# Whole-array products of the neighbouring delta batches moved into the slot between the two products of a level

### Which function is being tuned?

```python
def _gated_delta_scan(q, k, v, beta, g, s0):
    ...
    kb = k * beta[..., None]
    lower = jnp.einsum("nbhtd,nbhsd->nbhts", kb, k) * dec_strict
    rhs = jnp.concatenate([v * beta[..., None], kb * jnp.exp(gc)[..., None]], axis=-1)
    sol = lax.linalg.triangular_solve(
        lower + jnp.eye(CHUNK_A, dtype=lower.dtype), rhs,
        left_side=True, lower=True, unit_diagonal=True)
    u, w = sol[..., :dv], sol[..., dv:]
    a_intra = jnp.einsum("nbhtd,nbhsd->nbhts", q, k) * dec_incl
    ...
    def step(s, xs):
        qd, kd, uc, wc, ac, gl = xs
        v_new = uc - jnp.einsum("bhtk,bhkv->bhtv", wc, s)
        o = jnp.einsum("bhtk,bhkv->bhtv", qd, s) + jnp.einsum("bhts,bhsv->bhtv", ac, v_new)
        s = jnp.exp(gl)[..., None, None] * s + jnp.einsum("bhsk,bhsv->bhkv", kd, v_new)
        return s, o
```

### What was edited?

Only the order of TensorE's program changes, and with it the list of steps that numbers its semaphore. Every product that stood behind YT moves between W and Y: kk at level 0, qk at level 1, lt (and at of batch 0) at level 2, s behind o at level 3, and at behind W of level 4, next to tokk.

```diff
                     delta_W(b, 0)
                     if more:
                         delta_row(b + 1)
+                        delta_kk(b + 1)
                     delta_Y(b, 0)
-                    if more:
-                        delta_kk(b + 1)
                     delta_W(b, 1)
                     if b:
                         delta_wt(b - 1)
-                    delta_Y(b, 1)
-                    if b == 0:
+                    else:
                         delta_qk(0)
                     if more:
                         delta_qk(b + 1)
+                    delta_Y(b, 1)
                     delta_W(b, 2)
                     if b:
                         delta_u(b - 1)
-                    delta_Y(b, 2)
                     if more:
                         delta_lt(b + 1)
                     if b == 0:
                         delta_at(0)
+                    delta_Y(b, 2)
                     delta_W(b, 3)
                     if b:
                         delta_o(b - 1)
+                        delta_s(b - 1)
                     delta_Y(b, 3)
-                    if b:
-                        delta_s(b - 1)
+                    delta_W(b, 4)
                     if more:
                         delta_at(b + 1)
-                    delta_W(b, 4)
                     delta_tokk(b)
                     delta_Y(b, 4)
                     delta_tokv(b)
```

More of the change, by code:

```diff
@@ L375, in build_step @@
             + [s for b in rng(NB) for s in
[L376 to L381, removed]
+               [("W", b, 0)] + [x for x in [("row", b + 1), ("kk", b + 1)] if b + 1 < NB] + [("Y", b, 0), ("YT", b, 0)]
+               + [("W", b, 1)] + [("wt", b - 1)] * (b > 0) + [("qk", 0)] * (b == 0) + [("qk", b + 1)] * (b + 1 < NB) + [("Y", b, 1), ("YT", b, 1)]
+               + [("W", b, 2)] + [("u", b - 1)] * (b > 0) + [("lt", b + 1)] * (b + 1 < NB) + [("at", 0)] * (b == 0) + [("Y", b, 2), ("YT", b, 2)]
+               + [("W", b, 3)] + [x for x in [("o", b - 1), ("s", b - 1)] if b] + [("Y", b, 3), ("YT", b, 3)]
+               + [("W", b, 4)] + [("at", b + 1)] * (b + 1 < NB) + [("tokk", b), ("Y", b, 4), ("YT", b, 4), ("tokv", b),
+                                                                   ("W", b, 5), ("YT", b, 5)]]
             + [(x, NB - 1) for x in ("wt", "u", "o", "s")],
```

### What does the profiler show before the change?

The page is one execution under the profiler, slowest core; times in us unless marked ns, Lnnn a source line. Parts: engine busy times, 40 slices in busy tenths (PEclk is TensorE's granted clock), DMA queues, the critical chain, the costliest instruction groups (busy, mean ns, idle before and its releaser), DMA issues.

```text
span 1983.6 us, 27594 instructions
## 1 busy us (share of the span) xinstructions
PE 1796.7 (91%) x11653; PEld 1089.1 (55%) x11653; DVE 707.2 (36%) x1577; ACT 539.8 (27%) x1065; POOL 105.5 (5%) x158
## 2 busy tenths in 40 slices
PE   5989999999899979998889899998999999899886
PEld 3668865455555564443355687645555555644333
DVE  2565412473351132222235643117634211422222
ACT  3444321231350122111235433203224301212112
POOL 2012100001000010000000221000100000000000
PEclk8989999999999979999979999999999999799998
DMA  9324402303115317999772352122041233299990
GB/s 332 135 86 178 176 1 92 83 22 135 48 42 202 137 50 302 428 428 427 282 263 86 129 182 87 48 95 54 7 174 43 85 150 146 88 417 427 428 419 35
DMA packets 96106, 344.50 MB, mean 174 GB/s; under 512 B 21114, under 2 KB 23378, under 8 KB 83568
## 3 DMA queue, kind: packets, MB, share of 16 engines
q1 hardware_dynamic: 93040, 338.36, 44.2%
q0 software_dynamic: 2944, 4.39, 1.0%
HBM read 339.31 MB, written 3.41 MB: 173 GB/s over the span
## 4 chain that ended last, share of the span: by engine, by line
PE 77%; DVE 8%; ACT 7%; issue 3%; DMA 2%; DVEq 1%; SPq 1%; ACTq 0%; PEld 0%; PEldq 0%
PE PS L677 16%; PE PS L1416 11%; PE PS L1443 6%; PE PS L766 5%; PE PS L1319 4%; PE PS L684 4%; PE PS L660 3%; PE PS L1106 2%; PE PS L1220 2%; DMA ring<-in_ada_w_dram 2%; PE PS L1304 2%; PE PS L880 2%; PE PS L893 2%; PE PS L1362 2%; PE PS L725 2%
## 5 line engine op out<-in xcount | busy, mean ns | idle before, releaser
L677 PE MATMUL PS<-hT,ring 128*128 128x384 f32 x1216 | 408.5, 491 | 16.4 <-DVE arena L2298 6.4
L1471 ACT ACTIVATE arena<-PS 128x256 f32<-128x256 f32 (+8 forms) x466 | 201.6, 444 | 587.3 <-PE PS L660 203.5
L677 PEld LDWEIGHTS PS<-hT,ring 128*128 128x128 f32 x1216 | 229.5, 191 | 179.9 <-issue 16.4
L766 PE MATMUL PS<-hT,ring 128*128 128x384 f32 x384 | 134.9, 509 | 3.6 <-ACT hT L1502 3.6
L1416 PE MATMUL PS<-arena 128*48 128x512 f32 x512 | 127.1, 592 | 0.0
L1416 PE MATMUL PS<-ring,arena 128*48 128x512 f32 x512 | 126.9, 592 | 0.0
L1443 PE MATMUL PS<-ring,arena 128*48 128x512 f32 x416 | 99.5, 621 | 10.3 <-issue 10.3
L766 PEld LDWEIGHTS PS<-hT,ring 128*128 128x128 f32 x384 | 75.9, 200 | 56.0 <-issue 8.6
L2421 DVE TENSOR_TENSOR hT<-hT,PS 48x512 f32<-48x512 f32 x32 | 33.8, 1057 | 196.7 <-ACT hT L1800 196.7
L1319 PE MATMUL PS<-arena,ring 128*128 128x384 f32 x256 | 85.1, 487 | 2.7 <-DVE arena L2320 2.7
L684 PE MATMUL PS<-ring,hT 128*128 128x512 f32 x192 | 83.2, 593 | 0.5 <-issue 0.5
(11 more groups left out here) (318 smaller groups left out, 2392.9 us busy)
## 6 DMA issues: line engine op xcount, KB each, us to landing
ring<-in_w_in_dram SPq DMA_DIRECT2D x26, 2048.0 KB, 9.3
ring<-in_w_expert_down_dram SPq DMA_DIRECT2D x26, 2048.0 KB, 14.3
ring<-in_ada_w_dram SPq DMA_DIRECT2D x24, 2048.0 KB, 11.5
arena<-in_w_expert_gate_dram SPq DMA_DIRECT2D x16, 2048.0 KB, 13.5
arena<-in_w_expert_up_dram SPq DMA_DIRECT2D x16, 2048.0 KB, 16.7
ring<-in_w_expert_gate_dram SPq DMA_DIRECT2D x16, 2048.0 KB, 12.4
ring<-in_w_expert_up_dram SPq DMA_DIRECT2D x16, 2048.0 KB, 16.4
arena<-in_w_expert_down_dram SPq DMA_DIRECT2D x6, 2048.0 KB, 23.3
```

The costliest lines, as they stand in the source:

```text
L677: ins = mm(out, w[:, k, 128 * c:128 * c + 128], hT[:, k, :], start=k == 0, stop=k == KT - 1)
L766: ins = mm(PS[:, j % 3, 0:N], w[:, k, 128 * (j % 4):128 * (j % 4) + 128], hT[:, k, :], start=k == 0, stop=k == KT - 1)
L1471: return f(out, in_, ACT.Copy)
```

### What were the times without the change?

| what | value |
|---|---|
| median of three runs | 1986.92 us |
| profiled execution: time, span | 1985.42 us, 1983.6 us |
| TensorE busy over the span | 1796.7 us (91%) |
| VectorE, ScalarE busy | 707.2 us (36%), 539.8 us (27%) |
| delta stage, first layer | from 123.85 us |
| delta stage, last Y of the second layer at | 1242.66 us |
| window 165 to 175 us: TensorE busy, granted clock | 10.00 us, 1.00 |
| window 123.8 to 143.2 us: TensorE busy, granted clock | 12.73 of 19.40 us, 0.88 |
| window 143.2 to 156 us: TensorE busy, granted clock | 12.50 of 12.80 us, 0.79 |
| u with state, 16 products, first start to the start of Y (1205.89 to 1207.87) | 1.98 us |
| av of batch 1 starts on VectorE (behind at of batch 0) | 139.38 us |

### What was expected?

TensorE was taken to bound the delta stage, with no work added or removed. Steady batches were to change under 1 us either way and batch 0's loss and gain to roughly cancel in each layer: 1987 us, range 1983 to 1991.

### What happened to the run time?

Run time stayed within half a per cent, down by 0.34%.

The changed kernel takes 1978.36 us (median of 6 runs, 1973.89 to 1980.64) against 1987.04 us; its time is 0.9966 of before, 95% interval 0.9949 to 0.9982. A second series of the same pair gave 0.9961, 0.9948 to 0.9974. So the kernel is some 7 us faster, where no change was forecast. The profiled execution spans 1975.6 us against 1983.6 us, with the same 27594 instructions. The ratios are not exactly the quotients of the medians. One execution of the kernel before, at 4678.4 us, is left out of every comparison.

A forecast was written before the change was run, and what follows sets the result against it.

The forecast's parts named there:

- The step that failed: Level 4 of the steady batches: parting s and at loses about as much as the 0.04 us at the lt level.
- The clock at z: z product at the end of batch 4: no term given; half clock was forecast only for batch 0.
- The steady batches: Delta stage: products moved into the W-to-Y slot gain 0.02 us or lose 0.04 us a level, under 1 us over all batches.
- Batch 0, where loss and gain were said to cancel: Batch 0: 0.3 to 1.3 us lost against about 0.9 us gained, roughly cancelling in each of two layers.
- The loss at level 1: Batch 0: TensorE idles until 132.9 for the query lengths, with Y, YT and X copy behind qk; 0.3 to 1.3 us per layer.
- The prediction's way to a slower kernel: Batch 0: new idle stretches keep TensorE at half clock longer, four at about 2 us each, giving 1995 us; slower 0.09.
- The gain behind it: Batch 0, level 3: av(1), X0 of batch 1 and V come about 0.9 us sooner, against the 3.34 us wait ahead of Y.
- the cause that was named: Batch 0: at(0) is ready sooner, so av(1), X0 of batch 1 and V at level 3 come about 0.9 us sooner.

### Why was the prediction wrong?

The forecast was 1987 us, range 1983 to 1991, within 0.3% with a chance of 0.84. The kernel came out at 1978.36 us, 0.34% faster.

- The step that failed: the prediction summed the transposes called at, moved from ahead of W of level 4 to behind it, as a matter of TensorE's own time, "about as much" as 0.04 us lost, and never asked what else ends at the batch's end. They shorten a wait of TensorE there, ahead of z, a 1024-deep projection of eight products (16 rows) that fills time at the end of batch 4 (line 677). z writes the PSUM bank out of which VectorE makes its modulation factors, and waits until VectorE has made them. VectorE's chain from V of level 4 over the state update and the key factors to those factors is as long as ever, 4.3 us, but TensorE now does 0.43 us more work beside it, and as much less ahead of it. The wait fell from 1.40 to 0.95 us, and a like wait in batch 2 from 0.61 to 0.17 us: 1.8 us in both layers, and the clock adds to it (below).
- What shows this as the main cause: with at alone moved behind W of level 4 in batches 1 to 4 of the kernel before, the ratio was 0.9968 (0.9954 to 0.9981), the whole gain. With TensorE's order untouched and only VectorE's state update moved behind the factors in batches 2 and 4, which cut the same waits to 0.67 and 0.31 us, it was 0.9973 (0.9959 to 0.9987). With the wait made 1.73 us in the changed kernel by VectorE work alone it was 1.0001 (0.9986 to 1.0015), no gain. With at alone put back in the changed kernel it was 0.9990 (0.9972 to 1.0009), which points the same way, though its interval taken by itself leaves room for most of the gain.
- The clock at z, put at nothing: a half clock was only thought of as a cost in batch 0. In the trace of before, z ran in 7.09 us in both layers, about the first half of it at the lower of the two clocks, in that of after in 5.40 us: 3.4 us of the 8.0 us between the two spans. That much is not lost each time. Over all traces, z fell to half clock in 3 of 10 cases behind an unfilled wait of 1.40 to 2.17 us, and in 0 of 12 behind a wait of at most 0.97 us or a filled one, and it ran at full clock four times behind exactly 1.40 us, so the wait is not the only condition.
- The clock in all executions: the mean granted clock of an execution moved with its time. On one chip it was 0.9678 on average in the kernel before and 0.9698 in the changed one, with the longer wait in the changed one 0.9668, and with four added products that fill most of the wait in the kernel before, and start z no sooner, 0.9701; that last kernel measured 0.9980 (0.9967 to 0.9993), faster. At 1.6 us for each 0.001, as the executions of the kernel before go, the clock is about 3.3 us of the gain, an estimate. The Trainium skill, "TensorE: Matmul & The Clock Gate", section "Part 1: The HAM clock gate", says that the throttled clock is the default and that activity releases it. The rise of the clock with a shorter or a busier wait agrees with that (0.9698 and 0.9701 against 0.9678). A filler of eight products, which put z off by 0.35 us, does not fit in: its clock fell from 0.9687 to 0.9677 and the kernel slowed, 1.0023 (1.0003 to 1.0043), which stays unexplained.
- The steady batches, right: taking four whole-array products (eight rows) from between levels into the slot between W and Y was said to give 0.02 us each and under 1 us in all. Batches 1 and 3 went from 23.25 to 23.22 us and from 25.04 to 25.01 us. The saved switches went into the wait for the X copy, as said.
- Batch 0, where loss and gain were said to cancel: right in kind, mis-sized in both terms. The loss at level 1 (qk waits for the query lengths) was put at 0.3 to 1.3 us; from W of level 1 to W of level 2 it went from 5.89 to 8.39 us in the first layer and from 4.91 to 8.40 us in the second. The range was right at full clock, and the other 2.2 us in each layer are the half clock in qk (3.7 us where 1.98 us would do) and in Y and YT behind it (1.76 us to the next W in place of 1.26 us). The prediction's way to a slower kernel, a half clock behind the new idle stretch, did happen there. The gain behind it was put at 0.9 us; from W of level 2 to Y of level 3 the time fell by 2.0 and 2.1 us, and what follows that Y by 2.3 and 1.4 us, the half clock behind the old 3.34 us wait. Of the 2.0 us only 0.7 us is the cause that was named, VectorE's av of batch 1 starting sooner (3.48 and 2.80 us behind W of level 2); the other 1.3 us came from VectorE's X0 products behind av, which no longer run beside GpSimd's (1.27 us in place of 2.60 us). Together batch 0 went from 31.26 to 29.45 us and from 29.37 to 29.26 us. Over all traces it took 29.4 to 32.8 us in the old order and 28.4 to 29.5 us in the new one. The new order in batch 0 alone measured 0.9989 (0.9971 to 1.0006), about 2 us, which that interval does not tell from none.
- Open: where the clock falls besides z. In the traces the time outside the delta stage varied from 1655 to 1665 us for the same work, and a trace shows one execution of many.

### What carries over to other kernels?

When a product is moved in an engine's program, ask of every wait further down the same program what the other engine's chain starts from: work moved from ahead of that chain's start to behind it shortened the wait by its full length here (0.45 and 0.44 us for four transposes), though the engine looked gapless between the levels. Ask too what the wait is for: this one was for a PSUM bank, and the product behind it read nothing of what it waited for. No run here gave z another bank. Cutting a short wait of TensorE ahead of a long product was worth more than its length, as the clock fell behind it in some executions. Filling it is less sure: four products gained 4 us, eight lost as much. And where the clock falls differently from run to run, the range has to span its share, and three runs do not show that: they lay from 1982.12 to 1987.16 us, and 31 others of the same kernel from 1976.72 to 1988.68 us.

### What was not expected of the hardware?

- VectorE's X0 products in batch 0 took 2.60 us beside GpSimd's products and 1.27 us without them (64 by 256, twice: 1.81 against 0.85 us; 128 by 256: 0.79 against 0.42 us). The new order parted them by chance. Moving VectorE's state update had the opposite effect in batch 4: an X0T product of 128 by 256 came to start beside a GpSimd product and took 0.72 us in place of 0.42 us. The Trainium skill, "SBUF — State Buffer", section "SBUF: two separate sides", describes a pair of ports that a VectorE instruction with two SBUF inputs and a GpSimd instruction that reads SBUF hold in turn, each for its whole length; these rows agree.
- Two waits of 1.40 us behind small products, 2.8 us in sum, were followed in one execution by another 3.4 us lost to the clock.
- Behind the 2.27 us wait that the new order puts ahead of qk, qk took 3.41 to 3.76 us in all ten cases traced; in the old order, behind a wait of at most 0.61 us, it took 2.02 us in six cases of twelve and 2.98 to 3.75 us in the other six.
- The same program drew different clocks: z behind a 2.17 us wait took 6.84 us in one layer and 5.40 us behind 2.16 us in the next.
- Of 31 executions of the kernel before on one chip, 14 took more than 1986 us and the fastest 1976.72 us; the 10 with the transposes at alone moved all took 1975.63 to 1980.55 us.
